# A two-layer hybrid decoder step on eight cores: weight casts spread out, first weights staged in fp32, norm sums on GpSimd, and a head output with its values in the partitions

## The diff under test

- **Casts.** The 11 tiles of `ev_w_in` are no longer cast by DMA. SP loads them in fp32 into four staging buffers WSTG (1 MB a tile); ACT (even tiles) and DVE (odd tiles) convert them into WB, from where PE uses them for the first chunk and SP writes the bf16 copy back. The other 80 casts are spread: four in the first chunk's preparation, two in each later chunk's, and 45 in the first MLP, one per some products.
- **O** is computed feature-major: stationary V, state and U (64 columns), moving G3, r and G2r (128 columns), for the 16 prompt chunks. ACT copies it out of PSUM; the sums over a head's 64 partitions are products with the block-diagonal ones `bd1` (512 and 256 columns, once for the mean, once for the squares); logarithm and exponential work on whole tiles. The turn back falls away. The sample chunk keeps the old way (`*_sq*`).
- **Norm sums.** For all MLP norms but those of the first block POOL squares and adds (`pool_norm`), and PE adds over partitions with one product a half. In the odd mixer POOL adds in three steps (`pool_on1`), PE's one product stands behind the `gv` projection. Products wait for each normalized tile, not for the last.
- U's banks are taken before H's and O's; six MLP and six odd weight tiles are loaded earlier, the odd ones ahead of the late constants; final stores go out in two parts.

```diff
-    casts = [("ev_w_in", (10, 0), "cast_e0"), ("ev_w_in", (1, 2), "cast_e1"), ("ev_w_in", (3, 4), "cast_e2"), ("ev_w_in", (5, 6), "cast_e3"),
...
+    casts = [("ev_w_out", range(4), "cast_eo"), ("ff_w1", range(16), "cast_f0"), ("ff_w2", range(16), "cast_g0"), ("od_w_in", range(8), "cast_oi"),
...
+    def sp_stage(Y, u):
...
+        if u >= 4:
+            Y.wait_ge(*at("wc_v" if u % 2 else "wc_a", u - 4))
+        Y.e.dma_start(out=WSTG[u % 4][:, :], in_=dr[nm][i]).then_inc(*dma("wst%d" % (u % 4), u))
...
+    def act_wc(A, u):
+        if u % 2 == 0:
+            wc_ready(A, u)
+            A.e.activation(out=WB[u % NWS][:, :], in_=WSTG[u % 4][:, :], func=AF.Copy).then_inc(*inc("wc_a", u))
...
+        for h in range(12):
+            P.e.matmul(ot(ps, ch, h), VT[:, h * 64:(h + 1) * 64], G3[:, h * 2 * n + n:(h + 1) * 2 * n], start=h % 8 < 2, stop=False)
+        for h in range(12):
+            j, b = h // 2, 64 * (h % 2)
+            x = P.e.matmul(ot(ps, ch, h), state(ch, 0, h), rbuf(ch)[b:b + 64, j * n:(j + 1) * n], start=False, stop=False)
...
+    def pe_qsum(P, ch, nm, by, ready):
...
+            P.wait_ge(*at(ready, p, i))
+            P.e.matmul(ps[:, 0:b - a], bd1[:, :], Y1[:, a:b], start=True, stop=True).then_inc(*inc(nm, p, i))
...
+        st = steps_norm(order[0]) + [("wc", u) for u in range(NWS)]
+        for x in steps_prep(order[0]):
+            st.append(x)
+            if x[0] == "ev" and x[2] < 3:
+                st += [("wc", u) for u in range(NWS + 2 * x[2], min(NWS + 2 * x[2] + 2, NST))]
...
-        elif u == "slot":
-            pool_cast(G, 15 + 7 * ch.pos, 15 + 7 * ch.pos + 7)
...
+    pool_norms = [("f0", t0) for t0, _ in FHS[2:]] + [("f1", t0) for t0, _ in FHS] + [("y", t0) for t0, _ in FHS]
+
+    def pool_norm(G, nm, hs, k, ready):
...
+            key, before = norm_row(nm, hs, h)
...
+            if k == 0:
+                if before:
+                    G.wait_ge(*at("ssum", before, 7))
+                G.e.tensor_tensor(out=pq[h][:, 0:n], in0=x, in1=x, op=ALU.mult).then_inc(*inc("pqs", key, 0))
+                continue
...
+            G.e.tensor_tensor(out=pt[:, 0:n], in0=x, in1=x, op=ALU.mult).then_inc(*inc("pq", key, k))
+            G.wait_ge(*at("pq", key, k))
+            G.e.tensor_tensor(out=pq[h][:, 0:n], in0=pq[h][:, 0:n], in1=pt[:, 0:n], op=ALU.add).then_inc(*inc("pqs", key, k))
...
             if i + 1 < len(FBS):
-                for t0, n in FBS[i + 1]:
-                    pe_norm(P, ("f%d" % l, t0), n)
+                pe_norm_sum(P, "f%d" % l, FBS[i + 1])
             if l and i:
-                for t0, n in FBS[i - 1]:
-                    pe_norm(P, ("y", t0), n)
+                pe_norm_sum(P, "y", FBS[i - 1])
```

More of the change, by code:

```diff
@@ L233, in _build @@
     inv = top[0]
+    WSTG = [sb("WSTG%d" % i, 2048, at=inv - 18432 + 8192 * i) for i in range(4)]
     Q = [sb("Q%d" % i, 1024, F32R) for i in range(3)]
@@ L266, in _build @@
     sq = [sb("sq%d" % i, 384) for i in range(2)]
+    pq, pt = [sb("pq%d" % i, 384) for i in range(2)], sb("pt", 384)
     rs = sb("rs", 384)
@@ L1080, in ubuf, with pe_u_banks @@
         return UV if ch.sample else Ut
+    def pe_u_banks(P, ch):
+        for b in range(2):
+            for f in banks.free():
+                P.wait_ge(*f)
+            banks.use(("U", ch.pos, b), (sig("u_v" if b else "u_a"), (ch.pos,)))
     def pe_u(P, ch):
@@ L1091, in pe_u @@
         for b, h0, h1 in ((0, 0, 8), (1, 8, 12)):
-            for f in banks.free():
-                P.wait_ge(*f)
-            ps = banks.use(("U", p, b), (sig("u_v" if b else "u_a"), (p,)))
+            ps = banks.of("U", p, b)
             for h in range(h0, h1):
@@ L1130, in pe_ho, with ot @@
         ps = []
-        for e in range(2):
+        for i in range(2):
             for f in banks.free():
                 P.wait_ge(*f)
[L1134 to L1140, removed]
+            ps.append(banks.use(("O", p, i), (sig("osb"), (p, i))))
+        for h in range(12):
[3 more added lines that the diff above has]
+            x = P.e.matmul(ot(ps, ch, h), state(ch, 0, h), rbuf(ch)[b:b + 64, j * n:(j + 1) * n], start=False, stop=False)
         x.then_inc(*inc("Or", p))
+    def ot(ps, ch, h):
+        j, b = h // 2, 64 * (h % 2)
+        return ps[j // 4][b:b + 64, j % 4 * ch.n:(j % 4 + 1) * ch.n]
     def pe_h(P, ch):
@@ L1153, in pe_h @@
         x.then_inc(*inc("H", p))
[L1154 to L1158, removed]
+        ps = [banks.of("O", p, i) for i in range(2)]
+        for h in range(12):
+            x = P.e.matmul(ot(ps, ch, h), Ut[:, h * 64:(h + 1) * 64], G2r[:, h * n:(h + 1) * n], start=False, stop=h % 8 >= 6 or h >= 10)
+            if h == 7:
+                x.then_inc(*inc("O", p, 0))
+        x.then_inc(*inc("O", p))
     def dve_h(V, ch):
@@ new lines, in dve_q2, with act_q2 @@
+    def dve_q2(V, ch):
+        p, n = ch.pos, ch.n
+        for i, a, b in q_banks(n):
+            V.wait_ge(*at("mn", p, i))
+            V.wait_ge(*at("osb", p, i))
+            if p:
+                V.wait_ge(*at("yt", p - 1, 5))
+            V.e.scalar_tensor_tensor(out=cen[:, a:b], in0=banks.of("mn", p, i)[:, 0:b - a], scalar=-1.0 / 64, in1=Y1[:, a:b], op0=ALU.mult, op1=ALU.add).then_inc(*inc("cen", p, i))
+    def act_q2(A, ch):
+        p, n = ch.pos, ch.n
+        for i, a, b in q_banks(n):
+            A.wait_ge(*at("cen", p, i))
+            A.e.activation(out=Y1[:, a:b], in_=cen[:, a:b], func=AF.Square).then_inc(*inc("csq", p, i))
@@ L1437, in pe_step @@
             pe_o(P, ch)
-        elif u == "q4":
-            pe_q4(P, ch)
+        elif u == "q2" and not ch.sample:
+            pe_qsum(P, ch, "mn", "cen", "osb")
+        elif u == "q3" and not ch.sample:
+            pe_qsum(P, ch, "vr", "gl", "csq")
+        elif u == "q4" and ch.sample:
+            pe_sq4(P, ch)
         elif u == "eo":
@@ L2216, in pool @@
                 pool_ln2(G, N)
+            if B and 3 <= B.b < 7:
+                for k in (2 * B.b - 6, 2 * B.b - 5):
+                    pool_norm(G, "f1", FBS[0], k, f1_ready)
+        pool_ffn(G, 1)
+        for k in range(8):
+            pool_norm(G, "y", FBS[2], k, y_ready)
     def sp(e):
@@ L2222, in sp @@
             Y.e.dma_start(out=C[nm][:, :], in_=dr[nm]).then_inc(*dma("const", "all"))
+        for u in range(4):
+            sp_stage(Y, u)
         sp_x(Y, order[1])
+        for u in range(NST):
+            sp_stage_out(Y, u)
+            if u + 4 < NST:
+                sp_stage(Y, u + 4)
         sp_x(Y, order[2])
```

233 lines of the change are left out of this document (172 added, 61 removed), and 2 rows, old and new, of the table STAGE.

## The computation

```python
h = rmsnorm(x, ev_norm_g); p = h @ ev_w_in            # 1024 -> 2816 columns
yA = pool_mixer(p[..., :256])                          # window means
# RWKV-7 time mixing, 12 heads x 64, state S (value x key):
S = S * w - (S @ kk)[..., None] * (kk * a) + v[..., None] * k ;  o = S @ r
o = (o - mean(o)) * rsqrt(var(o) + 64e-5) * gn_g + gn_b   # over the 64 values of a head
o = (o + sum(r * k * r_k) * v) * g
x = x + concat(yA, o) @ ev_w_out
x = x + square(relu(rmsnorm(x) @ ff_w1[0])) @ ff_w2[0]    # 1024 -> 4096 -> 1024
q = rmsnorm(x) @ od_w_in                               # 1024 -> 2048: gMLP and RG-LRU
x = x + concat(gmlp(q), rglru(q)) @ od_w_out
x = x + square(relu(rmsnorm(x) @ ff_w1[1])) @ ff_w2[1]
y = rmsnorm(x)
```

## Baseline

| | us |
|---|---|
| median of 3 runs (lowest to highest) | 3099.31 (3090.18 to 3320.53) |
| the profiled execution | 3084.27 |
| its span on the slowest core (core 0) | 3082.7 |
| spans of the eight cores | 2989.6 to 3082.7 |
| busy on core 0: PE / PEld / DVE / ACT / POOL | 2587.5 / 2081.8 / 1358.5 / 1087.5 / 680.7 |

### One profiled run, no edit

How to read it: one execution, slowest core, us unless ns; L and a number is a source line. 1 busy time by engine, 2 the same in 40 slices (tenths; PEclk the granted TensorE clock), 3 DMA queues, 4 the chain that set the end, 5 groups by cost and what they waited for, 6 DMA issues and landing times.

```text
span 3082.7 us, 59375 instructions; the slowest of 8 cores (2989.6 to 3082.7 us)
## 1 busy us (share of the span) xinstructions
PE 2587.5 (84%) x21608; PEld 2081.8 (68%) x21608; DVE 1358.5 (44%) x2372; ACT 1087.5 (35%) x2449; POOL 680.7 (22%) x659
## 2 busy tenths in 40 slices
PE   0568779888899899898969999997777779998998
PEld 0467678777888888888845565676666645564666
DVE  0445545455556666666133223133555653133141
ACT  0345434454545555555123112021343333123031
POOL 1432333233434333334020000001343410000000
PEclk9888887688879999999579999999899889999999
DMA  9646864366646533331353222334443542232333
GB/s 113 181 109 158 164 110 94 127 165 165 165 123 183 167 133 117 118 114 70 113 160 127 78 101 83 110 132 146 136 133 122 166 138 103 76 103 103 103 130 106
DMA packets 117416, 388.81 MB, mean 126 GB/s; under 512 B 13920, under 2 KB 38816, under 8 KB 115424
## 3 DMA queue, kind: packets, MB, share of 16 engines
q1 hardware_dynamic: 114224, 337.30, 32.2%
q0 software_dynamic: 2912, 47.72, 11.3%
HBM read 411.30 MB, written 69.09 MB: 156 GB/s over the span
## 4 chain that ended last, share of the span: by engine, by line
PE 60%; DMA 9%; DVE 8%; issue 7%; ACT 6%; POOL 5%; SPq 3%; DVEq 0%; ACTq 0%; POOLq 0%
PE psb L1983 15%; PE psb L2005 15%; DMA WB<-bf_ev_w_in 9%; PE psb L450 4%; PE psb L904 3%; PE psb L1598 3%; PE psb L911 3%; SPq L2222 2%; PE psb L790 2%; PE psb L1337 2%; DVE XC L1830 2%; ACT Q L925 2%; PE psb L1642 1%; PE psb L605 1%; PE psb L1097 1%
## 5 line engine op out<-in xcount | busy, mean ns | idle before, releaser
L1983 PE MATMUL psb<-hf,WB 128*128 128x384 bf16 (+1 forms) x3072 | 464.4, 315 | 14.7 <-DMA WB<-bf_ff_w 8.8
L2005 PE MATMUL psb<-ac,WB 128*128 128x384 bf16 (+1 forms) x3072 | 459.9, 313 | 0.1
L1983 PEld LDWEIGHTS psb<-hf,WB 128*128 128x128 bf16 x3072 | 302.1, 98 | 177.0 <-issue 21.5
L2005 PEld LDWEIGHTS psb<-ac,WB 128*128 128x128 bf16 x3072 | 300.4, 98 | 159.7 <-issue 1.1
L2018 ACT ACTIVATE rl<-psb 128x384 f32<-128x384 f32 (+1 forms) x384 | 157.4, 461 | 650.8 <-PE psb L1983 650.8
L2031 DVE TENSOR_TENSOR ac<-rl 128x384 bf16<-128x384 f32 (+1 forms) x384 | 184.7, 522 | 287.6 <-ACT rl L2018 287.2
L450 PE MATMUL psb<-hb,WB 128*128 128x128 bf16 (+1 forms) x2992 | 203.4, 231 | 99.4 <-DMA WB<-bf_ev_w_in 95.6
L946 DVE TENSOR_TENSOR Q<-Q,psb 128x256 fp32r<-128x256 f32 (+1 forms) x432 | 174.6, 446 | 213.2 <-ACT Q L925 142.8
L450 PEld LDWEIGHTS psb<-hb,WB 128*128 128x128 bf16 x2992 | 185.9, 105 | 110.1 <-issue 109.1
L904 PE MATMUL psb<-Q,P 128*128 128x256 f32 (+1 forms) x1152 | 219.7, 314 | 30.9 <-DVE Q L946 29.5
L2040 DVE TENSOR_TENSOR xall<-xall,psb 128x384 f32<-128x384 f32 (+1 forms) x96 | 45.8, 518 | 388.8 <-PE psb L2005 388.8
(11 more groups left out here) (272 smaller groups left out, 4367.3 us busy)
## 6 DMA issues: line engine op xcount, KB each, us to landing
WB<-bf_ff_w SPq DMA_DIRECT2D x192, 512.0 KB, 3.2
WB<-bf_ev_w_in SPq DMA_DIRECT2D x187, 512.0 KB, 6.5
WB<-bf_od_w_in SPq DMA_DIRECT2D x72, 512.0 KB, 4.3
WB<-bf_ev_w_out SPq DMA_DIRECT2D x68, 512.0 KB, 10.5
bf_ff_w<-ff_w POOLq DMA_DIRECT2D x64, 512.0 KB, 17.1
WB<-bf_od_w_out SPq DMA_DIRECT2D x36, 512.0 KB, 5.0
xb<-xin SPq DMA_DIRECT2D x16, 512.0 KB, 3.5
xscr<-xb SPq DMA_DIRECT2D x16, 512.0 KB, 2.9
```

The lines of the kernel that those rows point to most:

```text
L1983: x = P.e.matmul(p[:, 0:n], w[:, k * 256 + c % 2 * 128:k * 256 + c % 2 * 128 + 128], hft(k, t0, n), start=k == 0, stop=k == 7)
L2005: x = P.e.matmul(p[:, 0:n], w[:, k * 128:k * 128 + 128], act_of(c, t0, n), start=c == 0, stop=c == 31)
```

## Expected

Early chunks were taken as bound by loads queued among seven casts, late ones by PE. Gains 43 (start), 173 (chunks), 26 (first MLP), 0 (odd mixer), 25 (second MLP) sum to 267: 3084 - 267 = 2817 us, range 2735 to 2890.

## Timing with the edit

The edit saved 6.8% of the run time.

Against the kernel before, the changed kernel takes 0.932 of the time (95% interval 0.927 to 0.937). Its median over four runs is 2998.35 us (2879.2 to 3148.33), against 3094.74 (3079.22 to 3320.53); in three of the four one die ran at a lower clock, and the ratio leaves such runs out. The profiled execution took 2879.2 us, its span 2877.5 on core 5: 205 us less than before, where I had forecast 267 and 2817. The range (2735 to 2890) holds it; the likeliest value was 62 us too low.

The account below looks back on a forecast made before the run.

Parts of the forecast that it names:

- two of my own signs: Signs of being right: even-mixer chunks of 72 to 76 us, PE clock above 0.9 there; odd-mixer rounds of 45 us.
- Start: Before the first turns: 17.8 MB pass in 59 us at 303 GB/s, turns start at 95 us, gain 43.
- Casts: Even mixer: with two casts a chunk, six prefetched tiles cover a 3.8 us stop, so early chunks run like late ones.
- 37 of some 74 us: Even mixer: DMA time a chunk needs, 7.7 us for two casts plus 29 for 17 tiles.
- so I give all chunks the late chunk's 75.4: Even mixer: every chunk priced at 75.4 us, against 84.8 on average; with the O terms 73.6, gain 173.
- O and head sums: Even-mixer chunk: 8.2 us leave PE, 5.4 and 3.3 come, net +0.5; the turns' wait of 2.3 goes.
- rival (a): Even mixer: PE waits at the ones products or O's groups double; 8 to 10 us a chunk, 2945 to 2975; chance 0.12.
- First MLP: First MLP: two norm stops shrink to single products, gain 29, less 3 us charged for casts: gain 26.
- the late constants stand behind six weight tiles, but ...: +1: Odd mixer's opening: constants queue behind 3.1 MB, 10 us, but first products skip the second block's norm; +1 us.
- 2.3 + 7.3 + 0.65 = 10.3: Odd-mixer round: start, `xr` and `gv` at 3.66 each, one product; sum ends at 10.3 us, +0.6 a round, +5.
- the opening norm shrinks like the other stops: -11: End of the odd mixer: the second MLP's opening norm shrinks, less the halves' serial scaling; 11 us saved.
- rival (b): MLPs: POOL's sums and DVE's squares collide at the port, 7 us a pair of norms, +48, 2865; chance 0.08.

Follow-up runs that it names:

- The two runs of the changed kernel: Changed kernel, seven casts at once in each of chunks 1 to 11, none later: 40 us into the chunk, ratio 0.930; at the chunk's start, 0.987.
- the run with one wait: Changed kernel with POOL's subtraction for v in each chunk waiting for DVE's `ka`: 2748.76 us (median), ratio 0.891.

## Review

### Why the prediction was right, and where it was wrong

The range held the result, but two of my own signs failed: chunks at a clock of 0.87, and odd rounds of 48.1 us.

*Start: right* (44.7 for 43): the queue without casts moves 292 GB/s in the first 50 us, against the 303 I took. Two small misses cancel: the last tile was in at 64.3 us, not 62, and from emptying `ev` 3 to the turns it took 27.3 us, not 31.

*Casts: the effect right, the reason too narrow.* The waits of 95.6 us went, as forecast, and with them most of the chunks' gain (128 us in the kernel before with only the casts thinned). But the number of casts decides only in one place: seven cost 19 us where nothing is waited for and 133 where SP's next tiles queue behind them. The two runs of the changed kernel show it; my "37 of some 74 us" of queue time did not bear on it.

*Chunks: the failed step is "so I give all chunks the late chunk's 75.4".* That number was no floor of PE's work but a mean over two clocks, and I subtracted PE time from it as if the clock were fixed. In the kernel before, behind 900 us, PE's clock falls to half behind six of seven waits of the turns, and behind three of seven waits for `Q`, which the collision of `ka` with POOL's subtraction makes. The change takes the turns' wait nearly away, but behind the wait for `Q` the clock now falls in every chunk; why, no run shows. The chunks take 72.0 or 78.3, nine of fifteen the long one: 75.8, where I had 73.6. That this is close is luck, as a gain and a loss that I had both left out nearly cancel. With `ka` out of POOL's way they take 68. I had such a collision before me, in the earlier trace rows, and put it only against the MLPs.

*O and head sums: right in sign, undersized* (2 to 4 us a chunk for 1.8, by the clock behind the turns' wait). Without the wait for `ka` it hardly shows: the kernel before with thinned casts and the changed one differ by 16.5 us over sixteen chunks. The three groups that replace the 8.2 us of the earlier trace rows, in the groups by shape of a short chunk:

```profile
L1188 PE MATMUL psb<-AR,Hp 64*64 64x128 f32 x24 | 1.5, 273 | 0.0
L1185 PE MATMUL psb<-G,VT 128*64 128x128 f32 x24 | 1.5, 273 | 0.0
L1209 PE MATMUL psb<-G2r,Ut 128*64 128x128 f32 x24 | 1.5, 273 | 0.0
```

They take 1.5 us each, inside my bounds and below my 1.8; the head sums take 3.3 (in the run with one wait), as forecast, and PE waits nowhere at the ones products; rival (a) did not come.

*First MLP: right* (23.1 for 26). No `ff_w1` or `ff_w2` tile is waited for, and the stop of 1.3 us is what two single products cost. The missing 3 us are more than explained by the 4.6 that the second half's scaling lost to POOL.

*Odd mixer: three steps failed.* First, "the late constants stand behind six weight tiles, but ...: +1". It was 9.2: the block's normalization starts 19.6 us after the MLP instead of 10.4, and sending the constants first gave 4 to 7 back (16.3 to 19.6 over the eight cores became 12.2 to 12.7). Second, "2.3 + 7.3 + 0.65 = 10.3": I took `xr` and `gv` at 3.66, their length behind eight products that the change removes; in their new place `xr`, behind a wait of 5.44 us (5.95 on core 7), takes 5.53 (5.96), and the sum ends 13.4 us (13.0) into the round. Third, "the opening norm shrinks like the other stops: -11": it shrank by 0.7, from 22.2 to 21.4 us, since DVE's scalings doubled beside POOL; in the run where POOL waits for them it is 8.8. Ahead of it the last two blocks took 55.8 us to finish, for 48.4: there PE waits 10.0 us for POOL's `Vn` (3.65 before), and 8.6 us of POOL's sums stand ahead of that, which I had put at 1. This last is read from the trace, not tested.

*Port: the collision came, in another place.* In rival (b) I weighed it in the relu steps: there the squares grew from 522 to 563 ns and cost PE nothing (83.20 us for 512 products, as before). It struck where DVE was on the path: the scalings (8.97 us beside POOL, 4.32 alone) and `ka` (2.16 and 0.94). The Trainium skill, "SBUF — State Buffer", section "SBUF: two separate sides", says that a DVE operation with two SBUF inputs and a POOL operation that reads SBUF exclude each other for a whole instruction; both pairs here are of that kind, and the trace agrees: `ka` ends 0.8 us behind POOL's subtraction.

*Second MLP: right* in its dense part (24.7 for 25), with the wait of 29.9 us that I had put at 30; own buffers remove it.

*Uncounted:* the tail gave 6.6 us, close to the "few" I left out, and the stretch ahead of the first MLP 2.3.

### What to carry to other kernels

When PE waits a microsecond or two at one place in every turn of a loop, look at its clock right behind the wait, over several turns, before pricing the wait at its length: here 1.2 us less of waiting gave 7.6 a chunk. Ask of a moved operation not how long it takes but what stands in the ring in front of its consumer, at which clock that runs, and whether DVE and POOL now read SBUF at the same time on the path. Transfers that stop a queue cost little where the next tiles are already sent (19 us for seven casts a chunk, 133 elsewhere), so place them before thinning them.

### What I had not expected of the hardware

The same chunk of the same kernel took 72.0 or 78.3 us, in no fixed order, as PE's clock came back some 6 or 20 us after the same wait of 1.90 us; with 0.69 it did not fall there. In the kernel before with thinned casts, a wait of 1.91 us at the same place left the clock full in 7 of 15 chunks; one chunk spent about half of its 91.9 us at half clock, its neighbour took 71.0 at full. What decides whether the clock falls, and how soon it returns, was not tried.
